# Weight rows of the last three products in transfers of two chunks, over 14 pairs of buffers

**Profiler page.** One profiled execution on the slowest core, in us unless ns is written; L12 is line 12 of the kernel. 1 busy time (PEld: TensorE's weight loads), 2 busy tenths in 40 slices (PEclk: granted clock), 3 DMA queues, 4 the chain that ended last, 5 costly groups with the idle time before them and its releaser, 6 DMA issues.

```text
span 370.8 us, 5401 instructions; the slowest of 8 cores (365.9 to 370.8 us)
## 1 busy us (share of the span) xinstructions
PE 329.3 (89%) x2134; PEld 191.8 (52%) x2134; DVE 156.0 (42%) x296; ACT 115.6 (31%) x254; POOL 31.6 (9%) x77
## 2 busy tenths in 40 slices
PE   0597999999999999999999999976997799997763
PEld 0566766765776657574569766552433333331111
DVE  0507587539652546333145599981121011101002
ACT  1415865354333219132153428431100000000001
POOL 0042003012111104000000011000000000000000
PEclk9999999999999999899999999996999699999998
DMA  7999999999999999999999999999999999999980
GB/s 163 325 317 296 346 307 300 322 318 311 336 336 332 308 325 333 337 332 310 338 323 327 337 289 293 306 333 318 324 335 314 318 330 331 339 330 307 334 285 32
DMA packets 32186, 114.92 MB, mean 310 GB/s; under 512 B 3808, under 2 KB 4208, under 8 KB 31904
## 3 DMA queue, kind: packets, MB, share of 16 engines
q1 hardware_dynamic: 30240, 108.11, 90.0%
q0 software_dynamic: 960, 4.10, 3.4%
q10 hardware_dynamic: 960, 2.36, 2.1%
HBM read 113.27 MB, written 1.29 MB: 309 GB/s over the span
## 4 chain that ended last, share of the span: by engine, by line
PE 72%; DMA 16%; DVE 5%; ACT 4%; issue 1%; SPq 1%; DVEq 0%
PE ps_T L586 28%; DMA wraw<-in_wall 14%; PE ps_A L572 8%; PE ps_A L578 7%; PE ps_A L575 7%; PE ps_R L594 3%; PE ps_A L586 3%; DMA x<-in_xT 2%; PE ps_M L673 2%; PE ps_M L658 2%; PE ps_M L729 2%; PE ps_T L754 2%; PE ps_M L696 1%; PE ps_R L608 1%; SPq L541 1%
## 5 line engine op out<-in xcount | busy, mean ns | idle before, releaser
L1289 DVE SCALAR_TENSOR_TENSOR cv<-xp,vec,cv 128x292 f32<-128x292 f32 x72 | 37.6, 522 | 30.3 <-ACT cv L1070 28.6
L572 PE MATMUL ps_A<-xh,whi 128*128 128x288 f32 x224 | 37.9, 312 | 13.4 <-ACT xh L1016 13.1
L572 PEld LDWEIGHTS ps_A<-xh,whi 128*128 128x128 f32 x224 | 31.4, 193 | 31.9 <-issue 18.7
L1224 DVE TENSOR_TENSOR wlo<-wraw,whi 128x1024 fp32r<-128x1024 f32 x20 | 24.5, 1223 | 52.1 <-ACT whi L1001 52.0
L1001 ACT CAST whi<-wraw 128x1024 fp32r<-128x1024 f32 x20 | 20.9, 1046 | 54.0 <-DMA wraw<-in_wcore 37.8
L575 PE MATMUL ps_A<-xl,whi 128*128 128x288 f32 x224 | 35.2, 301 | 0.0
L575 PEld LDWEIGHTS ps_A<-xl,whi 128*128 128x128 f32 x224 | 32.2, 193 | 0.0
L586 PE MATMUL ps_T<-wraw,xown 128*64 128x512 f32 x116 | 27.6, 597 | 0.0
L578 PE MATMUL ps_A<-xh,wlo 128*128 128x288 f32 x160 | 24.6, 296 | 0.0
L1649 POOL COPY cnew<-xp 128x6 f32<-128x6 f32 x24 | 12.5, 520 | 135.9 <-ACT xp L1065 135.9
L578 PEld LDWEIGHTS ps_A<-xh,wlo 128*128 128x128 f32 x160 | 22.6, 190 | 0.0
(11 more groups left out here) (380 smaller groups left out, 499.6 us busy)
## 6 DMA issues: line engine op xcount, KB each, us to landing
wraw<-in_wall SPq DMA_DIRECT2D x74, 512.0 KB, 14.8
wraw<-in_wcore SPq DMA_DIRECT2D x45, 512.0 KB, 11.2
wlate<-in_wall SPq DMA_DIRECT2D x24, 512.0 KB, 18.5
keys_c<-in_wall SPq DMA_DIRECT2D x12, 512.0 KB, 14.4
conv_c<-in_wcore SPq DMA_DIRECT2D x6, 512.0 KB, 14.0
conv_c<-in_wall SPq DMA_DIRECT2D x6, 512.0 KB, 14.7
b_c<-in_wall SPq DMA_DIRECT2D x6, 512.0 KB, 14.5
frames_c<-in_wall SPq DMA_DIRECT2D x5, 512.0 KB, 13.6
```

Source lines behind the costliest of these rows:

```text
L572: pe.matmul(out, whi[:, h, column[k]], xh[:, k, :], start=k == 0, stop=False)
L1224: tt(low(s), chunk(s), whi[:, n % HI_RING, :].bitcast(F32), ALU.subtract).then_inc(split_lo, 1)
L1289: stt(cv[:, u, :], xp[:, u, 1 + tap:1 + tap + CW], v1(V_CONVW + tap * SB + b), cv[:, u, :], ALU.mult, ALU.add).then_inc(tap_chain if tap < ...
```

**Starting point.**

| | before |
|---|---|
| time, median of 3 runs | 369.61 us (369.41 to 370.9) |
| the profiled execution's own time | 372.63 us |
| its span on the slowest core | 370.8 us |
| spans of the eight cores | 365.9 to 370.8 us |
| TensorE busy | 329.3 us (89%) |
| bytes moved by the core, mean rate | 114.92 MB, 310 GB/s |
| busy share of the 16 DMA engines, 290 to 360 us | 0.96 to 1.02 |
| last weights used from / output written at | 363.39 us / 368.30 us |

**Computes.**

```python
y_ssm = yg @ lp['w_ssm_proj']                     # 2048 -> 1024
y_mla = o @ lp['w_mla_proj']                      # 2048 -> 1024
mix = (g_ssm * y_ssm + g_mla * y_mla) @ lp['w_out']            # 1024 -> 1024
h = _layernorm(ALPHA * x + mix, lp['ln1_g'], lp['ln1_b'])
ff = jnp.square(jax.nn.relu(h @ lp['w_up'])) @ lp['w_down']    # 1024 -> 4096 -> 1024
y = _layernorm(ALPHA * h + ff, lp['ln2_g'], lp['ln2_b'])
```

**Modification.** The chunks of `out`, `up` and `down` are loaded two at a time: one transfer of 1 MB takes 256 neighbouring rows, and partition j gets rows 2j and 2j+1 as 8 KB in one piece. The first chunk of a pair then holds the even rows and the second the odd ones, and `turn_rows` takes every second column to match. The buffers of these chunks are 14 fixed pairs: 5 of the ring (its eleventh is left out), 4 of the late ones, and the rooms named conv, keys, b, skip and frames; the single spares query, values and probs are no longer used there. A pair is given out to the next two chunks when both its buffers have been given back, in that order, and one semaphore counts for both. `skip0` and `skip1` are two additional buffers in the room of the latent outputs (`olT`), which also join the single loads ahead of `out`; some small tiles move to make that room. All other loads stay as they were.

```diff
-          "probs")
+          "probs", "skip0", "skip1")
...
+PAIRED_FROM = SEQ_OF["out", 0]
+PAIRS = [b for b in range(0, RING - 1, 2)] + [RING + b for b in range(0, LATE, 2)] + [
+    RING + LATE + SPARES.index(n) for n in ("conv0", "keys0", "b0", "skip0", "frames0")]
...
-          "b0": ("gs", 0), "b1": ("gs", 0), "values": ("gm", 0), "probs": ("mla", 3)}
-    out = [(RING + LATE + i, SEQ_OF[at[n]]) for i, n in enumerate(SPARES)]
+          "b0": ("gs", 0), "b1": ("gs", 0), "values": ("gm", 0), "probs": ("mla", 3), "skip1": ("mla", 6)}
     last = SEQ_OF[f"x{SLOTS - 1}", 0]
-    return out + [(RING + i, last + (4 if i >= LATE_SPLIT else 0)) for i in range(LATE)]
+    out = [(RING + LATE + i, SEQ_OF[at[n]] if n in at else last) for i, n in enumerate(SPARES)]
+    return out + [(RING + i, last + (i >= LATE_SPLIT)) for i in range(LATE)]
...
-    for s in range(len(ORDER)):
+    for s in range(PAIRED_FROM):
         if waiting and s >= waiting[0][1] + len(free):
             free.insert(0, waiting.pop(0)[0])
...
+    joined, until_now = dict(joins()), {b: s for s, b in enumerate(out)}
+    ready = {b: max(until_now.get(b, -1), until_now.get(b + 1, -1), joined.get(b, -1), joined.get(b + 1, -1))
+             for b in PAIRS}
+    ready[RING + LATE + SPARES.index("frames0")] = SEQ_OF["ssm", 4]
+    for s in range(PAIRED_FROM, len(ORDER), 2):
+        b = min(PAIRS, key=lambda b: (ready[b], b))
+        out += [b, b + 1]
+        ready[b] = s + 1
     return out
...
-        ynT = at("ynT", [P, 2, 4, 2, W], Z_OL + 1024)
+        ynT = at("ynT", [P, 2, 4, 2, W], Z_OL + 1536)
         sqj = after("sqj", [P, N])
-        yg = after("yg", [P, 2, N])
-        assert end[0] <= Z_END
+        assert end[0] <= Z_OL + 8192
+        yg = z_tm
...
-        ffT = at("ffT", [P, 4, 4, 2, W], Z_OL + 8192)
-        assert end[0] <= Z_END
+        skip_c = at("skip_c", [P, 2, CK], Z_OL + 8192)
+        ffT = at("ffT", [P, 4, 4, 2, W], Z_E)
...
         def wait_raw(engine, name):
             s = SEQ_OF[name]
-            engine.wait_ge(raw_loaded[BUFFER_OF[s]], 16 * LOADS_OF[s])
+            engine.wait_ge(raw_loaded[BUFFER_OF[TRANSFER_OF[s]]], 16 * SIGNALS_OF[s])
...
+                elif name == "skip1":
+                    wait_bank(sp, "M", "sE")
+                elif name == "skip0":
+                    sp.wait_ge(em_ready, 3)
...
+                if TRANSFER_OF[s] < s:
+                    continue
+                for r in range(s, s + 1 + (s >= PAIRED_FROM)):
+                    buffer = BUFFER_OF[r]
+                    if r >= PAIRED_FROM and SPARES[max(buffer - RING - LATE, 0)] == "frames0":
+                        wait_bank(sp, "M", "Y1")
+                    if LOADS_OF[r] > 1:
+                        sp.wait_ge(chunk_used, max(q for q in range(s) if BUFFER_OF[q] == buffer) + 1)
...
-                sp.dma_start(chunk(s), (wcore, wall)[src][i]).then_inc(raw_loaded[buffer], 16)
+                if s < PAIRED_FROM:
+                    sp.dma_start(chunk(s), (wcore, wall)[src][i]).then_inc(raw_loaded[BUFFER_OF[s]], 16)
+                else:
+                    two = wall[i:i + 2].rearrange("a p c -> (a p) c").rearrange("(j q) c -> j (q c)", q=2)
+                    sp.dma_start(chunk_pair(s), two).then_inc(raw_loaded[BUFFER_OF[s]], 16)
...
-            def turn_rows(job, rows):
+            def turn_rows(job, rows, paired=False):
...
-                    mm = pe.transpose(out[:, j * P:(j + 1) * P], rows[:, j * P:(j + 1) * P], ident)
+                    c = slice(j // 2 * 2 * P + j % 2, (j // 2 + 1) * 2 * P, 2) if paired else slice(j * P, (j + 1) * P)
+                    mm = pe.transpose(out[:, j * P:(j + 1) * P], rows[:, c], ident)
```

More of the change, by code:

```diff
@@ L88 @@
 SPARES = ("frames0", "frames1", "query", "conv0", "conv1", "keys0", "keys1", "b0", "b1", "values", "decay0", "decay1",
-          "probs")
+          "probs", "skip0", "skip1")
 FRAMES_UNTIL, DECAY_UNTIL = SEQ_OF["uv1", 3], SEQ_OF["mla", 2]
+PAIRED_FROM = SEQ_OF["out", 0]
+PAIRS = [b for b in range(0, RING - 1, 2)] + [RING + b for b in range(0, LATE, 2)] + [
+    RING + LATE + SPARES.index(n) for n in ("conv0", "keys0", "b0", "skip0", "frames0")]
 def joins():
     at = {"frames0": ("C", 0), "frames1": ("C", 0), "decay0": ("gm", 0), "decay1": ("gm", 0), "query": ("C", 4), "conv0": ("uk6", 0), "conv1": ("uk6", 0), "keys0": ("z1", 0), "keys1": ("z1", 0),
-          "b0": ("gs", 0), "b1": ("gs", 0), "values": ("gm", 0), "probs": ("mla", 3)}
-    out = [(RING + LATE + i, SEQ_OF[at[n]]) for i, n in enumerate(SPARES)]
+          "b0": ("gs", 0), "b1": ("gs", 0), "values": ("gm", 0), "probs": ("mla", 3), "skip1": ("mla", 6)}
     last = SEQ_OF[f"x{SLOTS - 1}", 0]
-    return out + [(RING + i, last + (4 if i >= LATE_SPLIT else 0)) for i in range(LATE)]
+    out = [(RING + LATE + i, SEQ_OF[at[n]] if n in at else last) for i, n in enumerate(SPARES)]
+    return out + [(RING + i, last + (i >= LATE_SPLIT)) for i in range(LATE)]
 def buffers():
-    free, waiting, out = list(range(RING)), joins(), []
+    free, waiting, out = list(range(RING)), sorted(joins(), key=lambda j: j[1]), []
     until = {RING + LATE + i: DECAY_UNTIL if n[:5] == "decay" else FRAMES_UNTIL
              for i, n in enumerate(SPARES) if n[:5] in ("decay", "frame")}
-    for s in range(len(ORDER)):
+    for s in range(PAIRED_FROM):
         if waiting and s >= waiting[0][1] + len(free):
@@ L114, in buffers @@
         free.append(out[-1])
+    joined, until_now = dict(joins()), {b: s for s, b in enumerate(out)}
[6 more added lines that the diff above has]
+        ready[b] = s + 1
     return out
 BUFFER_OF = buffers()
-LAST_IN = {b: s for s, b in enumerate(BUFFER_OF)}
+LAST_IN = {b: s for s, b in enumerate(BUFFER_OF[:PAIRED_FROM])}
 LOADS_OF = [BUFFER_OF[:s + 1].count(BUFFER_OF[s]) for s in range(len(ORDER))]
+TRANSFER_OF = [s - (s >= PAIRED_FROM and (s - PAIRED_FROM) % 2) for s in range(len(ORDER))]
+SIGNALS_OF = [sum(BUFFER_OF[r] == BUFFER_OF[TRANSFER_OF[s]] and TRANSFER_OF[r] == r for r in range(s + 1))
+              for s in range(len(ORDER))]
 SLOT_STEPS = {2: ["rope_tr"], 3: ["n0_tr", "ck0_tr"], 4: ["n1_tr", "ck1_tr"], 5: ["C_tr"], 6: ["uk_tr0", "uk_tr1"],
@@ L352, in core_program @@
         sels = after("sels", [P, 8, OWN_S])
+        emsw = after("emsw", [P, HEADS_SSM, OWN_S])
+        seld = after("seld", [P, 2, HEADS_SSM, OWN_P])
+        assert end[0] <= Z_OL + 12288
         adg = after("adg", [HEADS_SSM, HEADS_SSM, OWN])
-        seld = after("seld", [P, 2, HEADS_SSM, OWN_P])
-        emsw = after("emsw", [P, HEADS_SSM, OWN_S])
         assert end[0] <= Z_END
@@ L393, in core_program @@
         y_tm = at("y_tm", [P, N], Z_OL)
-        ffT = at("ffT", [P, 4, 4, 2, W], Z_OL + 8192)
-        assert end[0] <= Z_END
+        assert Z_OL + 16384 <= Z_END
+        skip_c = at("skip_c", [P, 2, CK], Z_OL + 8192)
+        skip_l = at("skip_l", [P, 2, CK], Z_OL + 8192, F32R)
+        ffT = at("ffT", [P, 4, 4, 2, W], Z_E)
         spare = dict(zip(SPARES, (frames_c[:, 0, :], frames_c[:, 1, :], query_c[:], conv_c[:, 0, :], conv_c[:, 1, :], keys_c[:, 0, :], keys_c[:, 1, :],
                                   b_c[:, 0, :], b_c[:, 1, :], values_c[:],
-                                  decay_c[:, 0, :], decay_c[:, 1, :], probs_c[:])))
+                                  decay_c[:, 0, :], decay_c[:, 1, :], probs_c[:],
+                                  skip_c[:, 0, :], skip_c[:, 1, :])))
         spare_lo = dict(zip(SPARES, (frames_l[:, 0, :], frames_l[:, 1, :], query_l[:], conv_l[:, 0, :], conv_l[:, 1, :], keys_l[:, 0, :], keys_l[:, 1, :],
                                      b_l[:, 0, :], b_l[:, 1, :], values_l[:],
-                                     decay_l[:, 0, :], decay_l[:, 1, :], probs_l[:])))
+                                     decay_l[:, 0, :], decay_l[:, 1, :], probs_l[:],
+                                     skip_l[:, 0, :], skip_l[:, 1, :])))
         banks = {p: [ctx.enter_context(nc.psum_tensor(f"ps_{p}{i}", [P, N], F32)) for i in range(2)] for p in "ATRM"}
@@ L481, in chunk, with chunk_pair @@
             return wlate[:, buffer - RING, :] if buffer < RING + LATE else spare[SPARES[buffer - RING - LATE]]
+        def chunk_pair(s):
+            buffer = BUFFER_OF[s]
+            if buffer < RING:
+                tile = wraw[:, buffer:buffer + 2, :]
+            elif buffer < RING + LATE:
+                tile = wlate[:, buffer - RING:buffer - RING + 2, :]
+            else:
+                tile = {"conv0": conv_c, "keys0": keys_c, "b0": b_c, "skip0": skip_c, "frames0": frames_c}[
+                    SPARES[buffer - RING - LATE]][:]
+            return tile.rearrange("p a c -> p (a c)")
         def low(s):
@@ L525, in _ @@
                     sp.wait_ge(x_in[0], 16)
[L526 to L539, removed]
-                src, i = PLACE[name]
-                sp.dma_start(chunk(s), (wcore, wall)[src][i]).then_inc(raw_loaded[buffer], 16)
+                if TRANSFER_OF[s] < s:
```

(21 more changed lines are left out.)

**Predicted.** The prediction took the never-pausing transfers of the loads to bound the kernel, not TensorE. Its sum was 369.6 us less 4.5 for longer rows plus 0.9 for the last pair: 366.0 us, range 361.5 to 370.3 us.

**Effect.** The kernel now needs 4.4% more time.

| | before | after |
|---|---|---|
| time, median | 369.63 us (369.41 to 370.9) | 386.04 us (385.65 to 386.58) |
| ratio, 95% interval | | 1.0435 (1.0403 to 1.0467) |
| span of the slowest core, profiled | 370.8 us | 384.5 us |
| last landing on that core | 363.35 us | 376.14 us |
| DMA rate over 290 to 350 us, mean of the eight cores | 327 GB/s | 344 GB/s |

A forecast was written before the change was run, and what follows sets the result against it.

The forecast's parts named there:

- the form of the transfers: On the loads' path: the same 72 chunks, 37.7 MB, move in 8 KB rows instead of 4 KB and half as many transfers.
- would still never pause: From 262 to 363 us before the change: the loads' queue alone takes 96.3% of the engines' time, at 319 GB/s.
- slowest case: Paired loads: rate stays, last pair costs 0.9 us, one wait for a later buffer 1.6 us: 372.1 us; chance of slower 0.14.
- the two additional buffers as nothing: Load buffers: the two additional ones give little where transfers never pause, so they are counted as nothing.
- half of the 8%: Paired loads: 8 KB state input ran 8% faster per engine, partly taken from its neighbour; half counted, 4% of 118 us, 4.5 us.
- The last pair: Kernel's end: the last transfer brings two chunks, so one chunk more of matmuls stands behind the last landing, 0.9 us.

**Why the prediction was wrong.**

**The main cause.** The change was forecast to save 3.6 us and cost 16.4. What made it slower is one wait in the issuing queue: the transfers of the paired stage waited 21.4 us for the product Y1 (the second half of the SSD output), which only the pair in the frames' room has to wait for, and the DMA engines, which set the end of this kernel, moved nothing from 250 to 260 us and little on either side. With that wait put ahead of the frames' pair alone the ratio to the kernel before went from 1.0435 to 1.0046; with that wait alone added to the kernel before, without any pairs, its time rose from 373.38 to 391.57 us, in one execution. The Trainium skill, page "DMA: Bandwidth & Descriptors", section "Anatomy of one DMA — SWDGE (gpsimd) path", says, in its account of transfers issued from GpSimd, that a wait on a semaphore is served by the sequencer that issues, ahead of the transfer, and that the DMA engines only work off their queues. The trace, where SyncE issues, agrees: the engines finished what had been issued up to 240 us and then stood at a share of 0.00 until SyncE issued again at 262.01 us, though the late buffers were free (with the wait corrected the first transfer into them went out at 246.51 us).

**The step that failed.** The prediction said that what the change alters on the path is the form of the transfers, 8 KB rows and half as many of them, and took for granted that the transfers would still never pause. But the diff rewrote the conditions of issue too, and that step was not worked through. A condition written for one pair was true for all the ring's and late buffers' pairs, because an index clamped at zero named the frames. The prediction's slowest case had a pair that waits for the later of its two buffers and holds up the queue once, for 1.6 us. The queue was held up for 21.4 us, and by another wait than that one.

**The second omission.** The prediction counted the two additional buffers as nothing, and the buffers that the pairs gave up it did not count at all. At the changeover from the single loads to the pairs the kernel before had single buffers to fill, one at 247.5 us and four from 256 to 260 us; the pairs use neither query nor values nor probs there, and a ring pair is free only with its later half. With the wait corrected, the DMA share over 256 to 276 us was still 0.905 (0.998 before). Making the pairs begin with `up` did not change that (0.893, ratio 1.0038); with other buffers besides, so that 14 chunks could be issued early, the share was 0.999 and the ratio 0.9954. So 0.84%, about 3 us, went there: the changeover, with its pairs that wait for their later buffer, cost more than the 1.6 us of the slowest case.

**The rate.** The prediction took half of the 8% by which the state input, the one load of the kernel before with 8 KB rows, was faster: 4%, 4.5 us (4% of its 118 us is 4.7). With the wait corrected, 8 KB rows gave 337.8 GB/s and the same transfers with rows of 4 KB 329.9, which is 2.4%, in the mean of eight cores and one profiled execution of each. On 118 us of transfers that is 2.8 us. In the change itself, after its hole, the rate was 344 GB/s against 327, 5%. But from 20 to 168 us, where both kernels load single chunks with 4 KB rows, the change's execution already ran at 326.5 GB/s against 322.0 (DMA share 1.00 in both), 1.4% more, before any pair was loaded. The term so had the right sign, and by the one comparison that changes the row alone it was too large: 2.8 us for 4.5. Taking less than the full 8% was right; whether the reason given for it, a neighbouring queue that became slower meanwhile, is the true one was not tested.

**The last pair.** The prediction put two chunks behind the last landing instead of one, 0.9 us more. Measured were 1.96 us of matmuls for 1.10, so this step held.

With the wait corrected and the changeover filled as well, the kernel measured 0.46% (0.23 to 0.69%) faster than before, 1.7 us of 374. That is near 2.8 us from the rate less 0.9 us for the last pair, but the agreement is in part luck. That kernel pairs only the 64 chunks of `up` and `down`, and its rate over 290 to 350 us was 332.5 GB/s, 0.8% above the 329.9 of 4 KB rows: by that rate some 0.8 us of its 102 us of paired transfers (33.6 MB), an estimate, and no more than the last pair costs. What its 1.7 us consist of stays open.

**What to carry to other kernels.**

In a kernel whose end is set by transfers that never pause, a change to them is judged first by when each one may be issued: go through the waits ahead of every issue in order, for every buffer, and ask which producer ends last there. Here SyncE issued in order, and one blocked entry held up everything behind it for 21.4 us. Pairs of buffers needed more chunks in hand where the kernel passes from one stage to the next: with 10 issued early the DMA share fell to 0.905, with 14 it stayed at 0.999. So count the bytes that can be issued before the next buffer comes back against the time until it does. The longer row was worth 2.4% of the rate, 2.8 us, in the one comparison that changes it alone, where the wait cost 14 us.

**What the runs showed of the hardware.**

The time from issue to landing was no measure of how fast the transfers moved. Over 290 to 350 us the transfers of 1 MB into the ring's buffers show, in the profile's DMA issues (tile, queue, count, KB each, median us to landing), on the slowest core after the change

```profile
wraw<-in_wall SPq DMA_DIRECT2D x7, 1024.0 KB, 32.5
```

and with the wait for Y1 put ahead of the frames' pair alone

```profile
wraw<-in_wall SPq DMA_DIRECT2D x7, 1024.0 KB, 25.1
```

while the rate of the same cores in the same stretch was the higher one (344 against 335 GB/s) where the landing took longer. Time and rate multiplied give what was on its way at once, an estimate: 11.2 MB after the change and 8.4 MB with the wait corrected.

Over 290 to 350 us, in the mean of the eight cores and at a DMA share of 1.00, three kernels with 4 KB rows agree: 327 GB/s in the kernel before, 329 with the wait for Y1 added to it, and 330 with pairs in rows of 4 KB. Four with 8 KB rows do not: 344 after the change, 338 with the wait corrected, 337 with pairs from `up` on and 332.5 with 14 chunks in hand at the changeover. A part of the 344 belongs to that execution and not to the rows: from 20 to 168 us it moved 326.5 GB/s, and the other six 321 to 324. What makes the difference among the other three was not tried. The same kernel before took 369.6 us when the change was measured and 373.4 to 374.0 us on the chip of the later runs, so times were compared only as ratios to it as measured beside each.
